# Attention scores in tiles of 64 rows and 64 columns, without the masked quarter of each block

### What is the reference?

```python
# q, k, v: x @ w_in, split; per group: to blocks of 128 in the stream of each residue
scores = jnp.einsum('brnqhd,brnkhd->brnhqk', qb, kc) * (dh ** -0.5)   # 128 queries x 256 keys
rel = q_idx - k_idx
valid = (rel >= 0) & (rel <= n_win) & (blk_start + k_idx >= 0)
scores = jnp.where(valid[:, None], scores, -jnp.inf)
# softmax over the keys, times the values; the groups mixed by their denominators;
# a gated convolution beside it, gates, an output projection and a LayerNorm
```

### What does the change do?

The scores of a run of slots with the same keys were one product of 128 keys per head. Now each is two products of 64 keys each, the second written to partitions 64 to 127 of the PSUM tensor, and the 64 columns that lie in the masked quarter are left out. Those places of PSUM keep what they held; the values' products never read them.

```diff
+def score_products(d, jj):
+    sl, out, i = key_slots(d, jj), [], 0
+    while i < 8:
+        r, kb, q = sl[i]
+        n = 2 if i % 4 != 3 and i < 7 and sl[i + 1] == (r, kb, q + 1) else 1
+        cols = 128 * n
+        for c in range(2):
+            masked = (c == 0 and (i + n) % 2 == 1) or (c == 1 and i % 2 == 1)
+            out.append((i, c, cols - 64 if masked else cols))
+        i += n
+    return out
...
-                    i = 0
-                    while i < 8:
-                        r, kb, q = sl[i]
-                        n = 2 if i % 4 != 3 and i < 7 and sl[i + 1] == (r, kb, q + 1) else 1
-                        ko = (r * (nb + 1) + kb) * 128
+                    for i0, c, n in score_products(d, jj):
+                        r, kb, q = sl[i0]
+                        ko = (r * (nb + 1) + kb) * 128 + 64 * c
+                        o0 = i0 * 128 + (64 if c and i0 % 2 else 0)
+                        q0 = q * 128 + o0 - i0 * 128
                         for h in range(2):
-                            inst = e.matmul(pp[h][:, i * 128:(i + n) * 128], KT[buf][ROWS[h], ko:ko + 128],
-                                            QT[buf][ROWS[h], q * 128:(q + n) * 128], start=True, stop=True)
-                        i += n
+                            inst = e.matmul(pp[h][ROWS[c], o0:o0 + n], KT[buf][ROWS[h], ko:ko + 64],
+                                            QT[buf][ROWS[h], q0:q0 + n], start=True, stop=True, skip_group_check=True)
                     inst.then_inc(mm, 1)
```

### What did one profiled run look like?

The page is one execution under the profiler, slowest core; times in us unless marked ns, Lnnn a source line. Parts: engine busy times, 40 slices in busy tenths (PEclk is TensorE's granted clock), DMA queues, the critical chain, the costliest instruction groups (busy, mean ns, idle before and its releaser), DMA issues.

```text
span 910.6 us, 16448 instructions; the slowest of 8 cores (909.7 to 910.6 us)
## 1 busy us (share of the span) xinstructions
PE 877.7 (96%) x6202; PEld 498.2 (55%) x6288; DVE 473.4 (52%) x687; ACT 350.6 (39%) x513; POOL 73.7 (8%) x86
## 2 busy tenths in 40 slices
PE   3999999999999999999999999999999999999996
PEld 2885665565776756555544555445444444444442
DVE  4232457754575445855784445554733333333687
ACT  1104446545344354665532222222322222222576
POOL 4000000000000000000000000000000000000276
PEclk9999999999999999999999999999999999999998
DMA  9995201212020120212131212212395111200284
GB/s 156 158 168 76 47 15 34 36 24 48 2 35 2 24 49 11 48 24 48 25 58 36 47 29 42 47 18 41 51 222 139 31 28 35 41 1 1 97 297 184
DMA packets 21819, 56.38 MB, mean 62 GB/s; under 512 B 1776, under 2 KB 9968, under 8 KB 21232
## 3 DMA queue, kind: packets, MB, share of 16 engines
q0 software_dynamic: 16416, 36.44, 24.9%
q1 hardware_dynamic: 5040, 18.38, 5.9%
q10 hardware_dynamic: 288, 0.52, 0.2%
HBM read 83.39 MB, written 8.39 MB: 101 GB/s over the span
## 4 chain that ended last, share of the span: by engine, by line
PE 93%; issue 2%; DMA 2%; DVE 2%; ACT 1%; DVEq 0%; POOL 0%; ACTq 0%; POOLq 0%
PE pp L559 87%; PE pp L661 4%; PE pp L635 2%; DMA wr<-ws 2%; DVE PT L832 1%; ACT PT L718 1%; DVE ys L918 0%; POOL xC L995 0%; DVE rz L857 0%; DVEq L1052 0%; ACT junk L773 0%; DVE Uacc L863 0%; ACT junk L785 0%; DVE V L815 0%; DVE rz L869 0%
## 5 line engine op out<-in xcount | busy, mean ns | idle before, releaser
L559 PE MATMUL pp<-xC,wr 128*128 128x512 bf16 (+1 forms) x2498 | 530.1, 368 | 8.9 <-issue 5.2
L559 PEld LDWEIGHTS pp<-xC,wr 128*128 128x128 bf16 x2560 | 246.9, 98 | 271.1 <-issue 3.5
L718 ACT ACTIVATE PT<-pp 128x1024 bf16<-128x1024 f32 x96 | 93.0, 1021 | 99.7 <-PE pp L635 99.7
L815 DVE CAST V<-pp 128x512 bf16<-128x512 f32 (+1 forms) x74 | 48.5, 656 | 110.1 <-PE pp L559 109.9
L559 PE MATMUL pp<-wr,xC 128*128 128x256 bf16 x768 | 89.8, 275 | 12.1 <-DMA xC<-xo 12.1
L559 PEld LDWEIGHTS pp<-wr,xC 128*128 128x128 bf16 x768 | 81.7, 119 | 19.9 <-issue 12.4
L991 POOL DMA_DIRECT2D wr<-ws x53 | 28.1, 531 | 735.4 <-PE pp L559 726.8
L903 DVE TENSOR_TENSOR mS<-pp,gcS 128x512 f32<-128x512 f32 x32 | 22.1, 692 | 118.8 <-PE pp L559 118.8
L702 ACT ACTIVATE KT<-pp 128x512 bf16<-128x512 f32 (+1 forms) x72 | 41.2, 578 | 90.0 <-PE pp L559 90.0
L748 ACT ACTIVATE gcS<-pp,cst_sb 128x512 f32<-128x512 f32 x32 | 22.0, 688 | 112.1 <-PE pp L559 112.1
L832 DVE TENSOR_TENSOR PT<-PT,mk_bf 128x1024 bf16<-128x1024 bf16 x96 | 62.0, 684 | 2.0 <-ACT PT L718 1.7
(11 more groups left out here) (62 smaller groups left out, 685.6 us busy)
## 6 DMA issues: line engine op xcount, KB each, us to landing
wr<-ws POOLq DMA_DIRECT2D x41, 512.0 KB, 6.3
xt<-xtok SPq DMA_DIRECT2D x16, 512.0 KB, 6.3
out<-ob SPq DMA_DIRECT2D x14, 512.0 KB, 3.4
xH<-xh POOLq DMA_DIRECT2D x4, 1024.0 KB, 55.6
wr<-ws POOLq DMA_DIRECT2D x8, 384.0 KB, 5.9
xC<-xo POOLq DMA_DIRECT2D x4, 512.0 KB, 16.7
xC<-xo POOLq DMA_DIRECT2D x2, 1024.0 KB, 31.8
wo<-wo POOLq DMA_DIRECT2D x2, 1024.0 KB, 20.5
```

The costliest lines, as they stand in the source:

```text
L559: inst = e.matmul(ps[bank][:, c0:c0 + n], lhs[k], rhs[k], start=(k == 0), stop=(k == len(lhs) - 1))
L718: e.activation(out=pt_of(s, jj, h)[:, :], in_=pp[h][:, :], func=AF.Exp).then_inc(p_exp, 1)
L815: e.tensor_copy(out=o_ap, in_=i_ap).then_inc(v_out, 1)
```

### How fast was the old version?

| | |
|---|---|
| time, median of 3 runs | 912.62 us |
| the profiled execution's own time | 912.17 us |
| its span on the slowest core | 910.6 us (all cores 909.7 to 910.6) |
| TensorE (PE) busy | 877.7 us, 96% |
| VectorE, ScalarE, GpSimd busy | 473.4, 350.6, 73.7 us |
| granted TensorE clock, mean | 0.997 |
| scores, L635 | 640 products, 70 to 450 us of the span |
| values' products, L661 | 1,152 products |
| chain that ended last | 93% on PE |

### What happened to the run time?

Run time went up by 0.66%.

The change made the kernel 0.66% slower: the ratio of its time to the kernel before is 1.0066, with a 95% interval of 1.0049 to 1.0082. On the 912.69 us of the kernel before in these runs that is 918.7 us, 6.0 us more. (The median of all four of its runs was 938.5 us, because two of them had one die at a lower clock; the ratio leaves those out.) The forecast was 927 us, 14 us more.

A forecast was written before the change was run, and what follows sets the result against it. The prediction took TensorE to bound the kernel where the change acts. It summed 912.6 us, less 4 for fewer columns, plus 18 for breaks around the scores, to about 927 us, with a range of 909 to 939.

The forecast's parts named there:

- TensorE bounds this part, so its gain or loss reaches the end: Where the 48 score steps run, TensorE is busy 96% and carries 93% of the waits, so changes there arrive nearly whole.
- Four tiles run side by side, and leaving out a quarter of the columns saves at most 0.11 us a step, about 4 us net: Score products: 768 columns per tile take 0.32 us, 0.11 less, 48 times about 5 us; slower issue eats part.
- A break comes on both sides of the scores: In an attention step, TensorE loses time where the scores' new tile form meets the 64-row, 128-column stretches before and behind.
- Each break is worth 0.15 to 0.3 us, 18 us in all: Breaks around the scores cost 0.3 to 0.6 us a step, 14 to 28 us in 47 steps; 18 entered the sum.
- Going in, the first value product starts about 0.2 us after the last projection product's start: Timeline reading before the change, where projections give way to values' products: about 0.2 us, used to size the breaks.
- The other way: only a change of the row split makes TensorE break, and the time is 907.5 us: Strongest rival: no break around the scores, four tiles side by side, 907.5 us; any faster outcome had chance 0.11.

### Why the prediction missed the size

The kernel became 6.0 us slower (912.7 to 918.7 us). It was forecast to become 14 us slower, to 927. The main cause is a break of about 0.10 us in TensorE's work on each side of the scores, in 47 of the 48 attention steps, because the scores are now in tiles of 64 rows and 64 columns of the array and their neighbours, the values' products, in tiles of 64 by 128. The two breaks cost 9.5 us and outweigh the roughly 4 us that the fewer columns give back. The number that shows it: with only the scores or only the values' products in 64 by 64 tiles the kernel took 918.7 and 924.4 us, with neither or both 912.6 and 911.6.

Point by point:

- **TensorE bounds this part, so its gain or loss reaches the end.** Right. From the first value product ahead of the scores to the first projection product behind them a step grew from 1.220 to 1.348 us, on cores whose traces lack no product; 47 times 0.128 us is 6.0 us, the whole difference.
- **Four tiles run side by side, and leaving out a quarter of the columns saves at most 0.11 us a step, about 4 us net.** Right. With the scores issued twice in a row, the second set cost 0.343 us in the new form and 0.443 in the old: 0.10 us less, 4.8 us in 48 steps. With the quarter put back in the new form the kernel took 923.1 us, 4.4 more than without. The doubled number of products hardly set their pace: in the step looked at all 32 had started by 0.36 us, and the second set took 0.343 us for 0.32 us of columns.
- **A break comes on both sides of the scores.** Right in kind. From values to scores the distance grew from 0.345 to 0.439 us. From the scores back to the values it is 0.468 us, where it is 0.360 with the values in 64 by 64 tiles as well.
- **Each break is worth 0.15 to 0.3 us, 18 us in all.** This step failed: the breaks are 0.094 us going in and 0.108 going out, 9.5 us in all. With 9.5 in place of 18 the same sum gives 912.6 - 4 + 9.5 = 918.1 us. (The 18 is itself below 21, the middle of the 14 to 28 us that it was taken from, and no reason was given.) The size was read off the gap between the end of the value products' columns (about 215.15 us) and the next projection product (215.47), 0.3 us, and off 43 waits of 0.2 us for "issue". Both came of missing records. On that core a stretch with 40 weight loads of the projections has only 39 of their products; the missing one is the first, and its 0.213 us of columns were taken for idle time. Another core of the same execution, whose trace lacks none, starts the projections 0.44 us after the first value product and has no such wait. The page of before had the hint: 2,498 products and 2,560 weight loads in the same group. Of those 0.44 us 0.32 are columns, which leaves about 0.1 us for the border (the place where one form follows another), the value found afterwards.
- **Going in, the first value product starts about 0.2 us after the last projection product's start.** Misread. The two projection products from 213.48 us on start 0.216 us apart, at 213.48 and 213.70, so that the value product at 214.01 comes 0.31 us after the last. Of that 0.213 us are its columns; the rest is again the 0.1 us of a border.
- **The other way: only a change of the row split makes TensorE break, and the time is 907.5 us.** Refuted. Scores and values' products both have 64 rows, only the column split differs, and the breaks are there.

Split by the distances between starts, the loss is this. The breaks cost 47 times 0.202 us, 9.5 us. The scores alone, between neighbours of their own form, went from 0.443 to 0.360 us, which gives 3.9 us back. The distance from the values to the projections grew by 0.010 us, 0.5 us, and nothing here says why. That is 6.1 us, and the measured difference is 6.0.

The Trainium skill, "TensorEngine Tiling (Array Packing)", section "Key Properties", says that changing the tiling mode, and not just the tile, drains TensorE. The traces agree that a border costs time, and give the price that this kernel pays: 0.10 us, about the same whether the 64 by 64 stretch is the scores or the values. They also show the weight loads waiting at it. In the kernel before, the loads of the scores start 0.05 us ahead of the first product (214.31 and 214.36 us, same form before them), and 0.06 us ahead with both in 64 by 64 tiles (214.62 and 214.68); after the change they start at the same time as it (216.45 both). Whether TensorE drains in the strict sense, or only the loads can't run ahead over the border, no run here tells apart.

### What carries over to other kernels?

Count the changes of tile form in the order of work before counting columns. Here a border cost 0.10 us, as much as 240 columns at 2.4 GHz, and a stretch between two borders didn't earn that back by dropping 256 of its 1,024 columns. The finer form stopped losing only when the neighbouring values' products took it too, and even then it gave 0.1%, hardly clear of noise (ratio 0.9991, 0.9981 to 1.0000). Before a gap in a timeline is priced, compare the counts of weight loads and products beside it. If they differ, the gap may be a missing record, and another core of the same execution can show the place whole.

### What did the runs show of the hardware beyond that?

Weight loads in the 64 by 64 form took longer, though they carry half the weights. Groups of weight loads of the kernel after: values, then scores (busy us, mean ns of one).

```profile
L675 PEld LDWEIGHTS pp<-PT,V 64*128 64x128 bf16 x1152 | 33.3, 94 | 18.8 <-issue 15.0
L650 PEld LDWEIGHTS pp<-QT,KT 64*64 64x64 bf16 x1280 | 18.4, 107 | 4.7 <-issue 0.2
```

107 ns against 94. The Trainium skill, "TensorEngine Tiling (Array Packing)", section "Restrictions", lists Fast Weight Load among what column tiling disables; the sign of the difference agrees, but no run here shows that this is its cause. It hardly mattered: the loads overlap each other (1,280 of 107 ns keep the loading busy for only 18.4 us), and doubling the values' products and their loads at unchanged columns cost about 0.025 us a stretch.
